# Turning the residual to token rows on VectorE in 32x32 blocks instead of on TensorE

## What was changed

The 16 transposes on PE, the wait ahead of them and the two copies on ACT are taken out. In their place DVE makes 32 transposes. Each takes 32 partitions of `x` (32 channels out of each of the 8 channel tiles) for 32 tokens, 256 elements per partition in 8 blocks of 32x32, and writes the turned blocks to 32 partitions of `x_rows`. Input partitions start at 32a, output partitions at 32b; the four of one slot share a and run through b = 0..3. Four are issued in each "a" slot of j = 2..9, behind that slot's `split_low`. The first waits for two semaphores that are already at their values by then. Unit d0 now waits for the residual only.

```diff
@@ scalar, ffn slot
-                    if f == 1 and c == 2:
-                        act.wait_ge(sem("turned_in"), 9)
-                        for tt in range(NT):
-                            copy(x_rows[:, tt, :], ps[:, 4 + 2 * tt:6 + 2 * tt, :].rearrange("p a b -> p (a b)"))\
-                                .then_inc(sem("rows_ready"), 1)
@@ vector, ffn
+                def turn_residual(n):
+
+                    tt, a, b = n // 16, n // 4 % 4, n % 4
+                    if n == 0:
+                        dve.wait_ge(sem("turned_in"), 8)
+                        dve.wait_ge(sem("x5_ready"), 4)
+                    rows = x_rows[32 * b:32 * b + 32, tt, :].rearrange("p (k c) -> p k c", k=KT)[:, :, 32 * a:32 * a + 32]
+                    V.transpose(rows, x[32 * a:32 * a + 32, :, P * tt + 32 * b:P * tt + 32 * b + 32]).then_inc(sem("rows_ready"), 1)
+
                 def slot(c, kind, j, it=0):
                     before_last = c == 3 * FJ - 2
                     if not before_last and not (f == 0 and c in (0, 3 * FJ - 1)):
                         split_low(w0 + c + AHEAD, it)
+                    if f and kind == "a":
+                        for n in range(4 * max(j - 2, 0), min(4 * max(j - 1, 0), ROW_TURNS)):
+                            turn_residual(n)
@@ vector, end
-            dve.wait_ge(sem("rows_ready"), 2 * NT + 4)
+            dve.wait_ge(sem("rows_ready"), NT + 4 + ROW_TURNS)
@@ tensor, ffn up
                     if f and c == 1:
                         broadcast("ffn2")
-                        pe.wait_ge(sem("x5_ready"), 4)
-                        for tt in range(NT):
-                            for k in range(KT):
-                                at = P * (k % 4)
-                                ins = nc.tensor.transpose(ps[:, 4 + 2 * tt + k // 4, at:at + P], x[:, k, P * tt:P * tt + P],
-                                                          ident[:, :])
-                        ins.then_inc(sem("turned_in"), 1)
@@ tensor, ffn down
                     if f and j == 0:
-                        pe.wait_ge(sem("rows_ready"), 2 * NT + 4)
+                        pe.wait_ge(sem("x5_ready"), 4)
```

More of the change, by code:

```diff
@@ L140 @@
 PAIRED_OUT2 = 2
+ROW_TURNS = 32
 WIDE = S + 2
```

## What the kernel has to compute

```python
    x = x + merged @ w_o                       # the residual that this case is about
    h2 = rmsnorm(x, g_ffn)
    a, b = jnp.split(h2 @ w_up, 2, axis=-1)    # D_FF = 2816
    a = causal_dwconv3(a, ffn_conv_w, ffn_conv_b)
    x = x + (jax.nn.silu(a) * b) @ w_down      # the output, token rows
```

## Where the time went without the edit

| | |
|---|---|
| Median of 3 runs | 800.76 us (800.58 to 800.98) |
| The profiled execution's own time | 800.36 us |
| Its span in the trace | 798.5 us |
| Granted TensorE clock | 1.00 |
| PE busy | 788.4 us, 99% |
| DVE busy | 637.5 us, 80% |
| ACT busy | 445.1 us, 56% |
| POOL busy | 32.1 us, 4% |
| Second feed-forward | from about 610 us to the end |

### Its profile

How to read it: one execution, slowest core, us unless ns; L and a number is a source line. 1 busy time by engine, 2 the same in 40 slices (tenths; PEclk the granted TensorE clock), 3 DMA queues, 4 the chain that set the end, 5 groups by cost and what they waited for, 6 DMA issues and landing times.

```text
span 798.5 us, 11719 instructions
## 1 busy us (share of the span) xinstructions
PE 788.4 (99%) x4648; PEld 692.1 (87%) x4648; DVE 637.5 (80%) x943; ACT 445.1 (56%) x613; POOL 32.1 (4%) x32
## 2 busy tenths in 40 slices
PE   7899999999999999999999999999999999999998
PEld 7899778889999888888888887888899988888887
DVE  4998999997888997776887898755877777777775
ACT  7848677636556345454876655654436545545451
POOL 2000000000000000000000000000000121111210
PEclk9999999999999999999999999999999999999999
DMA  9997948964636875554354746544544555465411
GB/s 354 418 419 259 355 165 310 391 242 159 215 137 237 318 258 210 207 201 169 125 192 158 263 158 243 180 158 163 206 137 137 207 212 204 158 210 212 167 44 53
DMA packets 25909, 171.96 MB, mean 215 GB/s; under 512 B 2944, under 2 KB 3456, under 8 KB 5888
## 3 DMA queue, kind: packets, MB, share of 16 engines
q1 hardware_dynamic: 25712, 171.21, 58.2%
q10 hardware_dynamic: 144, 0.01, 0.0%
HBM read 170.16 MB, written 1.05 MB: 214 GB/s over the span
## 4 chain that ended last, share of the span: by engine, by line
PE 92%; DVE 5%; ACT 1%; DMA 1%; issue 1%; SPq 0%
PE ps L1763 57%; PE ps L1798 18%; PE ps L1805 9%; PE ps L1859 1%; DVE wlo L1102 1%; PE ps L2039 1%; DMA raw<-in_w_mem_kv 1%; PE ps L2072 1%; PE ps L2010 1%; PE ps L2011 1%; DVE wlo L1097 1%; ACT whi L530 1%; DVE side_x L1068 0%; PE ps L2154 0%; PE ps L2019 0%
## 5 line engine op out<-in xcount | busy, mean ns | idle before, releaser
L1102 DVE TENSOR_TENSOR wlo<-raw,whi 128x2048 fp32r<-128x2048 f32 (+1 forms) x130 | 287.2, 2215 | 62.2 <-ACT whi L530 57.8
L530 ACT ACTIVATE whi<-raw 128x2048 fp32r<-128x2048 f32 (+2 forms) x144 | 251.2, 1756 | 100.2 <-PE ps L1798 42.5
L1763 PE MATMUL ps<-whi,h_two 128*128 128x512 f32 x352 | 110.7, 396 | 0.0
L1763 PE MATMUL ps<-h_two,whi 128*128 128x256 f32 x544 | 99.5, 285 | 1.8 <-DVE wlo L1097 1.6
L1763 PEld LDWEIGHTS ps<-h_two,whi 128*128 128x128 f32 x544 | 84.7, 191 | 2.8 <-DVE wlo L1097 1.8
L1798 PE MATMUL ps<-h_two,whi 128*128 128x512 f32 x336 | 80.4, 390 | 0.0
L1763 PE MATMUL ps<-h_two,wlo 128*128 128x256 f32 x272 | 76.9, 283 | 0.0
L1763 PEld LDWEIGHTS ps<-whi,h_two 128*128 128x128 f32 x352 | 64.8, 188 | 13.3 <-issue 0.7
L1798 PEld LDWEIGHTS ps<-h_two,whi 128*128 128x128 f32 x336 | 62.1, 188 | 12.3
L1763 PE MATMUL ps<-whi,fhi 128*128 128x512 f32 (+1 forms) x178 | 69.0, 388 | 0.0
L1763 PE MATMUL ps<-whi,flo 128*128 128x512 f32 (+1 forms) x178 | 68.9, 387 | 0.0
(11 more groups left out here) (272 smaller groups left out, 1358.8 us busy)
## 6 DMA issues: line engine op xcount, KB each, us to landing
raw<-in_w_up SPq DMA_DIRECT2D x44, 1024.0 KB, 4.8
raw<-in_w_in SPq DMA_DIRECT2D x43, 1024.0 KB, 4.8
raw<-in_w_down SPq DMA_DIRECT2D x22, 1024.0 KB, 4.8
raw<-in_w_ada SPq DMA_DIRECT2D x14, 1024.0 KB, 5.2
raw<-in_branches SPq DMA_DIRECT2D x10, 1024.0 KB, 4.9
raw<-in_w_out SPq DMA_DIRECT2D x4, 1024.0 KB, 7.0
raw<-in_w_o SPq DMA_DIRECT2D x4, 1024.0 KB, 4.8
raw<-in_w_mem_kv SPq DMA_DIRECT2D x3, 1024.0 KB, 11.0
```

What stands on the lines that cost most here:

```text
L530: return nc.scalar.activation(dst, src, func, **kw)
L1102: V.tensor_tensor(wlo[:, w % SPLIT, c:UNIT], raw[:, slot, c:UNIT], f32(whi[:, w % SPLIT, c:UNIT]), ALU.subtract).then_inc(raw_done, 1)
L1763: ins = mm(out_, l, r, start=start and i == 0, stop=stop and i == 2, **kw)
```

## Timing with the edit

New time over old: 1.0126, so slower.

The changed kernel takes 810.91 us (median of 4 runs, 810.49 to 811.71) against 800.87 us before; the ratio is 1.0126, with a 95% interval from 1.0109 to 1.0144. It is 10.0 us slower. The prediction was 807.6 us in a range from 801.8 to 811.5: the direction and the mechanism hold, the size was 3.3 us short. The profiled execution took 810.49 us, its span is 807.9 us. Against before the span grew by 9.4 us, and what lies outside the span (device time less span) by 0.7 us (2.5 us in place of 1.8, medians of the runs).

A forecast was written before the change was run, and what follows sets the result against it. PE, 99% busy, bounds the kernel, with the DVE-ACT-POOL loop only 5% shorter (15.74 against 16.55 us). -1.75 + (8T - 5.74) - 0.85 at T = 1.9 gives +6.9 us, so 807.6 us, range 801.8 to 811.5.

The forecast's parts named there:

- The loop: Rounds of units a, g, d: DVE, ACT and POOL form a loop of 15.74 us against PE's 16.55; transposes lengthen it.
- The slack of 0.81 us: DVE's wait ahead of the g split, the only wait for PE in a round: 0.81 us.
- The head: Start of the second feed-forward: removing 16 PE transposes from the chain gains the whole 1.75 us.
- The price of four transposes: T, what four transposes put between the a and g splits on DVE: 1.9 us, at 0.45 us spacing.
- the same sum: Change of the end time: -1.75 + (8T - 5.74) - 0.85 = 8T - 8.34, +6.9 us at T = 1.9.
- The cheap end: Rival on DVE: transposes overlap, 0.32 us each, T = 1.28, +1.9 us, 802.7 us; chance 0.14 for T 1.1 to 1.65.
- Who notices: PE's g units: slack 3.48 us, used up at j = 5, then PE stops about 1.1 us every round.
- The slack at d10: PE's last d unit: it can bear 0.85 us of delay in `flo`; all beyond reaches the end.
- Hidden by idle DVE time: Rival: transposes fit DVE's free time, T under 1.04, up to the full 1.75 us gained, 799.0 us; chance 0.13.
- Half rate: Rival: DVE turns 4-byte elements at half rate, 0.73 us each, T = 3.0, +15.7 us, 816.5; chance 0.07 with T beyond 2.35.
- Cut into more instructions: Rival: the 32 DVE transposes become 256 single-block ones, 0.64 us in place of 0.45; counted with half rate, no own chance.
- part 5: Step on PE's waits at g units and d10: delay beyond 0.85 us at d10 reaches the end, +6.9 us in sum.

The follow-up runs named there:

- the two kernels that exceed a wait by 0.6 and 0.8 us: Changed kernel with all four transposes of a round moved ahead of the product (0.6; 799.83 us) or ahead of the a slot's split (0.8; 799.85 us).
- The kernel without a turn: Changed kernel with the DVE transposes left out too, x_rows zeroed by POOL, residual missing from the output: 799.18 us, ratio 0.9979 to before.
- the first three experiments: Changed kernel with each round's transposes moved: two ahead of a split, two behind d split 799.84 us; four ahead of a split 799.85; four ahead of product 799.83.
- the kernel with both turns: Kernel before with the 32 DVE transposes added at the changed kernel's places, PE transposes and ACT copies kept: 812.31 us, ratio 1.0149 to before.
- same-quadrant kernel: Changed kernel with all 32 transposes reading and writing partitions 0 to 31, three quarters of the residual missing: 803.71 us, ratio 1.0043 to before.

## Afterwards

### Why the prediction was right, and what it left out

- **The loop** (part of the bound). Shown: with the transposes out of it, at three places, the 10 us are gone while DVE executes the same instructions. The slack of 0.81 us is confirmed by the two kernels that exceed a wait by 0.6 and 0.8 us without losing anything.
- **The head**, 1.75 us. The kernel without a turn has 1.6 us less in all and 1.9 us less in the span.
- **The price of four transposes**, T = 1.9 us by a chosen spacing of 0.45. One takes 0.436 us and they start 0.467 us apart. T is 649.25 - 645.18 - 2.20 = 1.87 us in the two slots that read quadrant 0, 666.97 - 662.78 - 2.20 = 1.99 in the six others, 1.96 on average. By the same sum 8 x 1.96 - 8.34 = +7.3 us; the term was 0.5 us short. The cheap end (0.32 overlapping) was real too, but for transposes that stay in one quadrant.
- **Who notices.** The first g unit that waits is g5, for 0.78 us, with the product of 4; then about 0.9 us each. That is idle time counted from the modelled end of the last matmul; the rounds are 17.70 - 16.55 = 1.15 us longer, which is the 1.1 forecast. d10 waits 2.34 us where 2.6 was forecast. The slack at d10 was mis-sized. The forecast let d10 start at 790.36, from the start of a piece of the chain, and gave the signal 0.05 us. Here are d10's first matmul before the change and DVE's last `flo` after it:

```profile
790.20 0.39 PE L1763 MATMUL ps<-whi,fhi 128*128 128x512 f32 x1
797.07 0.69 DVE L1556 TENSOR_TENSOR flo<-fp,fhi 128x512 fp32r<-128x512 f32 x1 [0.70 <-ACT fhi L531]
```

  d10 starts at 790.20, and after the change it starts 797.91 - (797.07 + 0.69) = 0.15 us after `flo` is done. So the slack was 790.20 - 789.46 - 0.15 = 0.6 us in place of 0.85, and the sum becomes 8T - 8.1 = +7.6 us. In the trace d10 starts at 797.91 in place of 790.20, 7.7 us later.
- **The rivals.** Hidden by idle DVE time: false for this place, true for the places of the first three experiments, where 799.8 us came out against its 799.0. Half rate: false. Cut into more instructions: false, there are 32.
- **The step that fell short** is the end of part 5, where all delay beyond the slack was carried to the end one to one. PE's idle time was counted, but not that PE starts again at its lower clock: 1.7 us. The prediction names no clock at all, though it forecast idle time in front of PE's last unit. The second omission is the time outside the span, +0.7 us, which the sum took as fixed. 7.6 + 1.7 + 0.7 = 10.0 us, as measured.
- **Luck in the range.** Its upper end, 811.5 us, allowed for dearer transposes. It had no room of its own for the 2.4 us that the clock and the time outside the span added. With T at 2.1 us, within the 1.65 to 2.35 that the forecast gave its best chance, the sum gives +8.5 us, and these 2.4 us on top would have put the time at about 811.6, outside the range.

Best of all the kernels that compute the whole output are those with the transposes in DVE's waits: 799.83 to 799.85 us, 1.0 us (0.12%) under before, with intervals that end just under no change (0.9997 to 0.9999). Of the 1.75 us that the idea was worth, 0.7 go outside the span.

### What to carry to other kernels

An engine's idle time is of two kinds: waiting for the bounding engine, which can take in work, and waiting inside a loop that the engine itself closes, which work behind it lengthens. Follow one period's waits through all engines, add up the loop, and compare it with the bounding engine's period; the difference (0.81 of 16.55 us here, at an engine 80% busy) is all that a place inside the loop can bear, while the same instructions put directly in front of an operation that waits for another engine cost nothing up to that wait's length. And where a forecast leaves TensorE idle, allow for a slow restart (1.7 us here) as well as the idle time.

### What the runs showed of the hardware

- A VectorE transpose of 32 partitions x 256 fp32 elements in 32x32 blocks takes 0.436 us in the changed kernel and 0.40 us where all stay in one quadrant. A change of the quadrant between two of them raises their spacing from 0.335 to 0.467 us.
- VectorE transposes beside a POOL tensor_tensor don't slow it (2.61 us with and without). A split beside it does: the last one in the kernel before has no VectorE operation beside it and takes 1.29 us, while that of the earlier trace rows, with the split beside its first 1.46 us (672.33 to 671.50 + 2.29), takes 2.61.

```profile
785.17 1.29 POOL L513 TENSOR_TENSOR fg<-fg,spread_r 128x512 f32<-128x512 f32 x1 [10.92 <-ACT fg L530]
```

- The granted clock fell in all 4 runs of the changed kernel and in all 4 of the kernel with both turns (mean clock 0.998), whose profiled runs had 2.34 and 2.36 us of PE idle time in front of the last unit, but in only 1 of 4 of the same-quadrant kernel, whose profiled run kept the full clock after the same idle time of 2.34 us and whose g units had waited three times for 0.2 us in place of six times for 0.9; after 1.6 us it fell in none of 11. In the kernel with both turns the first matmuls after the gap were still fast, as the granted clock of two stretches shows:

```profile
799.60:800.60 1.00, 1.00 (x4) 0.83 (x5) 0.45 (x1) 0.00 (x0) 0.00 (x0) 0.97 0.00 0
800.60:804.00 3.40, 3.40 (x9) 2.64 (x8) 0.69 (x1) 0.00 (x0) 0.00 (x0) 0.51 0.19 70
```

  What decides between the run whose clock fell and those whose clock did not, after nearly the same idle time, stays open. That the earlier short waits count too is a guess; it wasn't tried.
- Instructions that are hidden in the span can still lengthen a launch: 32 one-column VectorE copies added 0.5 us outside it. What the time outside the span consists of stays open.
